# Sum of squares moved to GpSimd and the feature-major input, in a streaming-encoder block on one core

**Profile.** How to read it: one execution, slowest core, us unless ns; L and a number is a source line. 1 busy time by engine, 2 the same in 40 slices (tenths; PEclk the granted TensorE clock), 3 DMA queues, 4 the chain that set the end, 5 groups by cost and what they waited for, 6 DMA issues and landing times.

```text
span 536.2 us, 8105 instructions
## 1 busy us (share of the span) xinstructions
PE 523.9 (98%) x2769; PEld 449.6 (84%) x2769; DVE 337.5 (63%) x490; ACT 257.7 (48%) x362; POOL 30.2 (6%) x47
## 2 busy tenths in 40 slices
PE   7989999999999999999999999999999999999994
PEld 4889998888888888888888888888888888888883
DVE  5846685656668566568564757557475667556454
ACT  6874654444444344345354535344544445434342
POOL 1004041341000000000000000000000000000000
PEclk9999999999999999999999999999999999999999
DMA  8996976668565665564654554445444575655614
GB/s 287 395 308 189 283 210 213 191 189 271 161 197 190 188 202 188 183 189 154 191 160 159 172 172 163 160 162 188 158 156 156 174 268 187 197 191 174 211 51 156
DMA packets 60550, 104.53 MB, mean 195 GB/s; under 512 B 3408, under 2 KB 45296, under 8 KB 60016
## 3 DMA queue, kind: packets, MB, share of 16 engines
q1 hardware_dynamic: 58944, 98.78, 56.7%
q0 software_dynamic: 1296, 5.01, 3.0%
q10 hardware_dynamic: 288, 0.46, 0.2%
HBM read 101.34 MB, written 2.11 MB: 193 GB/s over the span
## 4 chain that ended last, share of the span: by engine, by line
PE 91%; DMA 4%; DVE 2%; SPq 1%; ACT 1%; issue 1%; DVEq 0%; ACTq 0%
PE acc L426 26%; PE acc L391 15%; PE acc L393 15%; PE acc L392 15%; PE acc L424 12%; DMA v<-x 2%; DMA w_raw<-w_blocks 1%; PE aux L583 1%; PE aux L559 1%; PE aux L471 1%; DVE w_lo L942 1%; PE acc L429 1%; PE aux L587 1%; PE aux L562 1%; PE aux L572 1%
## 5 line engine op out<-in xcount | busy, mean ns | idle before, releaser
L942 DVE TENSOR_TENSOR w_lo<-w_raw,w_hi 128x1024 fp32r<-128x1024 f32 x172 | 212.9, 1240 | 171.0 <-ACT w_hi L683 169.9
L683 ACT ACTIVATE w_hi<-w_raw 128x1024 fp32r<-128x1024 f32 x172 | 182.0, 1059 | 234.6 <-PE acc L393 117.2
L426 PE MATMUL acc<-acts,w_hi 128*128 128x512 f32 (+1 forms) x640 | 215.7, 387 | 0.0
L424 PE MATMUL acc<-acts,w_lo 128*128 128x256 f32 (+1 forms) x600 | 165.6, 276 | 1.3 <-DVE w_lo L942 1.3
L391 PE MATMUL acc<-w_hi,acts 128*128 128x512 f32 x382 | 150.5, 394 | 1.2 <-DVE w_lo L994 0.8
L393 PE MATMUL acc<-w_hi,acts 128*128 128x512 f32 x382 | 148.9, 390 | 0.0
L392 PE MATMUL acc<-w_lo,acts 128*128 128x512 f32 x382 | 148.7, 389 | 0.0
L426 PEld LDWEIGHTS acc<-acts,w_hi 128*128 128x128 f32 x640 | 119.0, 188 | 20.3
L424 PEld LDWEIGHTS acc<-acts,w_lo 128*128 128x128 f32 x600 | 113.3, 189 | 2.5 <-DVE w_lo L942 1.8
L391 PEld LDWEIGHTS acc<-w_hi,acts 128*128 128x128 f32 x382 | 71.7, 188 | 16.5 <-issue 1.5
L393 PEld LDWEIGHTS acc<-w_hi,acts 128*128 128x128 f32 x382 | 71.7, 188 | 15.2
(11 more groups left out here) (152 smaller groups left out, 316.8 us busy)
## 6 DMA issues: line engine op xcount, KB each, us to landing
w_raw<-w_blocks SPq DMA_DIRECT2D x140, 512.0 KB, 3.5
w_raw<-wo_blocks SPq DMA_DIRECT2D x32, 512.0 KB, 4.1
w_raw<-w_blocks SPq DMA_DIRECT2D x8, 256.0 KB, 6.2
v<-x SPq DMA_DIRECT2D x2, 1024.0 KB, 10.4
v<-x POOLq DMA_DIRECT2D x1, 2048.0 KB, 8.9
qk<-xT SPq DMA_DIRECT2D x7, 256.0 KB, 6.7
o<-ext_dram POOLq DMA_DIRECT2D x1, 1024.0 KB, 9.0
fgain<-final_gain POOLq DMA_DIRECT2D x1, 1024.0 KB, 8.2
```

The source lines that it names most:

```text
L424: nc.tensor.matmul(acc[:, bank:bank + n], w_lo4[:, u % RING, q, c], a_hi[:, k, tokens], start=False, stop=False)
L426: last = nc.tensor.matmul(whole, w_hi4[:, u % RING, q, c], acts[:, k, :, tokens], start=(k == 0), stop=(k == KT - 1))
L683: nc.scalar.activation(flat(w_hi[:, s, :, :]), w_raw[:, s, :], ACT.Copy).then_inc(hi_done, 1)
L942: nc.vector.tensor_tensor(flat(w_lo[:, s, :, :]), w_raw[:, s, :], flat(w_hi[:, s, :, :]).bitcast(f32), ALU.subtract).then_inc(lo_done, 1)
```

**Old kernel.**

| | us |
|---|---|
| median of 3 runs (537.28 to 537.75) | 537.65 |
| the profiled execution | 538.01 |
| its span in the profile | 536.2 |
| TensorE busy (98% of the span) | 523.9 |
| VectorE busy (63%) | 337.5 |
| ScalarE busy (48%) | 257.7 |
| GpSimd busy (6%) | 30.2 |

**Reference program.**

```python
def rms_norm(x, g):
    xf = x.astype(jnp.float32)
    y = xf * lax.rsqrt(jnp.mean(xf * xf, axis=-1, keepdims=True) + EPS)
    return (y * g.astype(jnp.float32)).astype(x.dtype)

for l in range(DEPTH):
    h = rms_norm(x, norm_gain[l])
    proj = jnp.einsum('btd,de->bte', h, w_in[l])
    qa, ka, va, ga, qb, kb, vb, gb, qi, ki, wi = jnp.split(proj, offsets, axis=-1)
    out_a = chunked_relpos_attention(heads(qa, H_A), heads(ka, H_A), heads(va, H_A), rel_bias[l])
    out_b = dsa_sparse_attention(heads(qb, H_B), heads(kb, H_B), heads(vb, H_B),
                                 qi.reshape(B, T, IDX_H, IDX_D), ki, wi, slopes)
    ya = out_a.reshape(B, T, D_A) * jax.nn.silu(ga)
    yb = out_b.reshape(B, T, D_B) * jax.nn.silu(gb)
    y = jnp.concatenate([ya, yb], axis=-1)
    x = x + jnp.einsum('bte,ed->btd', y, w_out[l])
return rms_norm(x, final_gain)
```

**Change tried.** The squares are taken from the feature-major slices in `xT_land` by GpSimd, unit by unit as they land: one multiply per unit, one add into `x_sum` for all but the first, and one last add of the two halves. Two matmuls with ones, after the first feature unit, give the sums along the free axis (`aux[2]`) and per token (`aux[3]`); VectorE and ScalarE make `rk` and `rstd` from them. The early token-major load, the squares on ScalarE and the diagonal matmuls go. The gain vector is loaded first on ScalarE's queue instead of GpSimd's; the narrow weights are split earlier on ScalarE and VectorE. On TensorE two matmuls with zeros (`keep_warm`) are added in the head, and the first two units run each product as soon as its own operand is ready. Declarations are left out of the diff.

```diff
@@ -236,6 +234,7 @@
         v_flat = v[:, :, :, :].rearrange("p b m c -> p (b m c)")
         o_flat = o[:, :, :, :].rearrange("p b m c -> p (b m c)")
+        x_square, x_sum = o_flat[:, 0:UK * T], o_flat[:, UK * T:2 * UK * T]
         bias_back = o_flat[:, D:2 * D].rearrange("p (h k) -> p h k", h=HEADS)
@@ -298,8 +297,6 @@
                 sp.wait_ge(lo_done, UNITS + (u - RING + 1))
                 load_features(u, w_blocks[0, :, :, :].rearrange("u p c -> p u c"))
-                if 1 <= u < 1 + TM:
-                    sp.dma_start(x_nat[:, u - 1, :], x[:, u - 1, :]).then_inc(x_landed[u - 1], 16)
 
@@ -334,8 +331,6 @@
         @block.gpsimd
         def _(pool):
-            pool.dma_start(gain[:, :], norm_gain).then_inc(gain_landed, 16)
-            pool.dma_start(bias_ext[:, 0:2 * MAX_REL + 1], rel_bias).then_inc(row_landed, 16)
             nc.gpsimd.memset(ident[:, :], 0.0).then_inc(cleared, 1)
@@ -346,6 +341,21 @@
             nc.gpsimd.iota(dist[:, :], pattern=[[-1, T]], base=P, channel_multiplier=1,
                            allow_small_or_imprecise_dtypes=True).then_inc(patterned, 1)
+            pool.dma_start(bias_ext[:, 0:2 * MAX_REL + 1], rel_bias).then_inc(row_landed, 16)
+
+            pool.wait_ge(xT0_landed, 16)
+            for u in range(UNITS):
+                pool.wait_ge(xT_landed[u], 16)
+                x_pair = flat(xT_land[:, UK * u:UK * u + UK, :])
+                if u == 0:
+                    nc.gpsimd.tensor_tensor(x_sum, x_pair, x_pair, ALU.mult).then_inc(summed, 1)
+                else:
+                    pool.wait_ge(summed, u)
+                    nc.gpsimd.tensor_tensor(x_square, x_pair, x_pair, ALU.mult).then_inc(squared, 1)
+                    pool.wait_ge(squared, u)
+                    nc.gpsimd.tensor_tensor(x_sum, x_sum, x_square, ALU.add).then_inc(summed, 1)
+            pool.wait_ge(summed, UNITS)
+            nc.gpsimd.tensor_tensor(x_sum[:, 0:T], x_sum[:, 0:T], x_sum[:, T:2 * T], ALU.add).then_inc(summed, 1)
 
@@ -367,7 +377,6 @@
             split_q(0)
             pool.wait_ge(ext_stored, 16)
-            pool.wait_ge(ssq_done, TM)
             windows = bass.AP(tensor=ext_dram.tensor, offset=ext_dram.offset + 1,
@@ -436,11 +445,16 @@
                                  start=True, stop=True)
 
+            def keep_warm():
+
+                nc.tensor.matmul(acc[:, 2 * CB:2 * CB + T], ki_bd[:, 0, 0:P], ki_bd[:, 1, :], start=True, stop=True)
+
             def first_k(a, w, start):
                 for m in range(TM):
                     nc.tensor.matmul(acc[:, m * CB:m * CB + CB], a[:, 0, m * P:m * P + P], w[:, 0, 0, :],
                                      start=start, stop=False)
 
+            keep_warm()
             pe.wait_ge(a0_done, 1)
@@ -448,11 +462,27 @@
             pe.wait_ge(half_lo, 1)
             first_k(a_hi, w_lo, False)
-            for u in range(HALVED):
+            keep_warm()
+
+            def early_k(k, a, w):
+                for m in range(TM):
+                    last = nc.tensor.matmul(acc[:, m * CB:m * CB + CB], a[:, k, m * P:m * P + P],
+                                            w[:, k // UK, k % UK, :], start=False, stop=False)
+                return last
+
+            for k in range(1, 2 * UK):
+                pe.wait_ge(ahi_done, k)
+                pe.wait_ge((half_hi, hi_done)[k % UK], k // UK + 1)
+                early_k(k, a_hi, w_hi)
+                pe.wait_ge(alo_done, k + 1)
+                early_k(k, a_lo, w_hi)
+                pe.wait_ge((half_lo, lo_done)[k % UK], k // UK + 1)
+                last = early_k(k, a_hi, w_lo)
+                if k % UK == UK - 1:
+                    last.then_inc(mm_done, 1)
+            for u in range(2, HALVED):
                 for kk in range(UK):
                     k = u * UK + kk
-                    if k == 0:
-                        continue
                     pe.wait_ge(alo_done, k + 1)
@@ -462,7 +492,14 @@
                 pe.wait_ge(alo_done, UK * u + UK)
                 unit(0, u)
-            for u in range(4):
+            feature_unit(1, 0, 1, CHUNK)
+            pe.wait_ge(cleared, 3 + HEADS)
+            pe.wait_ge(summed, UNITS + 1)
+            nc.tensor.matmul(aux[2][:, 0:T], ones_mat[:, :], x_sum[:, 0:T], start=True, stop=True)
+            for m in range(TM):
+                last = nc.tensor.matmul(aux[3][:, m:m + 1], x_sum[:, m * P:m * P + P], ones[:, :], start=True, stop=True)
+            last.then_inc(ssq_made, 1)
+            for u in range(1, 4):
                 feature_unit(1, u, 1, CHUNK)
@@ -487,11 +524,6 @@
                 last = nc.tensor.transpose(aux[0][:, m * P:m * P + P], ki_nat[:, m, :], ident[:, :])
             last.then_inc(kit_done, 1)
-            pe.wait_ge(cleared, 3 + HEADS)
-            pe.wait_ge(rk_cols_done, 2)
-            for m in range(TM):
-                nc.tensor.matmul(aux[2 + m][:, 0:P], ones_mat[:, :], rk_cols[:, m, :],
-                                 start=True, stop=True).then_inc(rk_made, 1)
 
@@ -697,6 +729,7 @@
                 nc.scalar.activation(low[:, half, :, 0:n], parts[:, :, n:2 * n], ACT.Copy).then_inc(low_out, 1)
 
+            act.dma_start(gain[:, :], norm_gain).then_inc(gain_landed, 16)
             act.dma_start(xT_land[:, 0, :], xT[:, 0, :]).then_inc(xT0_landed, 16)
@@ -724,20 +757,17 @@
             nc.scalar.preload_act_table(ACT.Sqrt)
             split_hi(0, 8)
-            split_hi(0, 9)
-            for m in range(TM):
-                act.wait_ge(x_landed[m], 16)
-                if m > 0:
-                    act.wait_ge(ssq_done, m)
-                nc.scalar.activation(o_flat[:, 0:D], x_nat[:, m, :], ACT.Square,
-                                     accum_out=ssq[:, m:m + 1]).then_inc(ssq_done, 1)
-                split_hi(0, 10 + m)
             act.wait_ge(nw_landed, 16)
             nc.scalar.activation(flat(nw_hi[:, :, :]), nw_raw[:, :], ACT.Copy).then_inc(nhi_done, 1)
-            act.wait_ge(var_done, 1)
+            split_hi(0, 9)
+            split_hi(0, 10)
+            split_hi(0, 11)
+            act.wait_ge(aux_read[2], 1)
+            nc.scalar.activation(rk[:, :], rk[:, :], ACT.Sqrt).then_inc(std_done, 1)
+            act.wait_ge(aux_read[3], 1)
             nc.scalar.activation(rstd[:, :], ssq[:, :], ACT.Sqrt).then_inc(std_done, 1)
+            nc.scalar.preload_act_table(ACT.Exp)
             split_hi(0, 12)
-            nc.scalar.preload_act_table(ACT.Exp)
             split_hi(0, 13)
@@ -755,9 +785,6 @@
             nc.scalar.activation(ki_both[rows[0], :], ki_bd[rows[0], 0, :], ACT.Copy).then_inc(kboth_done, 1)
             split_hi(0, 19)
-            for m in range(TM):
-                act.wait_ge(rk_made, m + 1)
-                nc.scalar.activation(rk[:, m * P:m * P + P], aux[2 + m][:, 0:P], ACT.Copy).then_inc(aux_read[2 + m], 1)
             features_low(1, 1, 1, QT)
@@ -1013,27 +1040,30 @@
                                            ALU.max).then_inc(pen_step, 1)
 
-            for c in range(8, 12):
-                split_lo(0, c)
-            dve.wait_ge(ssq_done, 2)
-            nc.vector.tensor_scalar(ssq[:, :], ssq[:, :], 1.0 / D, EPS, ALU.mult, ALU.add).then_inc(var_done, 1)
+            split_lo(0, 8)
+            dve.wait_ge(nhi_done, 1)
+            nc.vector.tensor_tensor(flat(nw_lo[:, :, :]), nw_raw[:, :], flat(nw_hi[:, :, :]).bitcast(f32),
+                                    ALU.subtract).then_inc(nlo_done, 1)
+            split_lo(0, 9)
+            split_lo(0, 10)
+            dve.wait_ge(ssq_made, 1)
+            nc.vector.tensor_scalar(rk[:, :], aux[2][:, 0:T], 1.0 / D, EPS, ALU.mult, ALU.add).then_inc(aux_read[2], 1)
+            nc.vector.tensor_scalar(ssq[:, :], aux[3][:, 0:TM], 1.0 / D, EPS, ALU.mult,
+                                    ALU.add).then_inc(aux_read[3], 1)
+            split_lo(0, 11)
             dve.wait_ge(std_done, 1)
+            nc.vector.reciprocal(rk[:, :], rk[:, :]).then_inc(rk_made, 1)
+            dve.wait_ge(std_done, 2)
             nc.vector.reciprocal(rstd[:, :], rstd[:, :]).then_inc(rstd_done, 1)
             dve.wait_ge(rstd_done, 1)
             nc.vector.tensor_scalar(half_rstd[:, :], rstd[:, :], 0.5, None, ALU.mult).then_inc(rstd_done, 1)
             nc.vector.tensor_scalar(q_rate[:, :], rstd[:, :], QK_SCALE, None, ALU.mult).then_inc(rated, 1)
             nc.vector.scalar_tensor_tensor(idx_rate[:, :], rstd[:, :], IDX_SCALE, rstd[:, :], ALU.mult,
                                            ALU.mult).then_inc(rated, 1)
-            for m in range(TM):
-                nc.vector.tensor_scalar(rk_cols[:, m, :], ident[:, :], rstd[:, m:m + 1], None,
-                                        ALU.mult).then_inc(rk_cols_done, 1)
             dve.wait_ge(rated, 2)
             nc.vector.reciprocal(q_unit[:, :], q_rate[:, :]).then_inc(rated, 1)
             for h in range(2):
                 nc.vector.tensor_copy(idx_rate0[rows[h], :], idx_rate[CHUNK:P, 0:1]).then_inc(rated, 1)
```

(14 more changed lines are left out.)

**Outcome.** New time over old: 1.017, so slower.

| | us |
|---|---|
| before, median of 4 runs (537.25 to 537.75) | 537.46 |
| after, median of 4 runs (545.89 to 547.67) | 546.23 |
| ratio, 95% interval | 1.017 (1.0157 to 1.0183) |
| span in the profile, before and after | 536.2 and 545.9 |
| GpSimd busy, before and after | 30.2 and 57.7 |

A forecast was written before the change was run, and what follows sets the result against it. TensorE was taken as the bound, busy 523.9 of 536.2 us. The sum was 537.65 - 2.6 (gain) + 6 (wait for the sum and slowed VectorE) = 541.0 us, within 534.8 to 546.0.

The forecast's parts named there:

- what the contention costs VectorE: In the head, VectorE slowed by GpSimd's operations beside it was put at about 0.5 us more.
- The single pair of rows that was read: From the profile before: a GpSimd operation took 1.89 us while VectorE's own took 1.60, against its mean of 1.24.
- The stand for the sum: After the first feature unit, TensorE was to wait 5 to 6 us for the end of GpSimd's chain.
- the 36 us forecast: End of GpSimd's chain in the head: some 28 us of operations, ending near 36 us.
- the row that was read: Start of GpSimd's chain, read from the profile before: the second feature-major input slice landing near 7.5 us.
- 1.8 forecast with the gaps: GpSimd's pace in the chain: 1.7 us per operation of 512 columns, with 0.1 us between two.
- The gain: Won on TensorE: about 2.0 us from two waits removed and 0.6 us in the head, 2.6 us taken off.
- The two stalls of TensorE: Waits of 1.35 and 0.61 us behind the token-major load and its squares on ScalarE, both to go, about 2.0 us.
- the 0.6 us forecast for the head: First two units' products start before the low weights are ready (a 0.49 us wait), gain vector earlier: 0.6 us won.
- the load of 2 MB: The load that goes; the prediction said TensorE did not itself wait for it.

**Why the prediction had the direction and not the cause.**

**The main cause.** GpSimd's squares and adds in the head stretch VectorE's operations, so the low parts of the weights and activations (the remainders that VectorE makes, needed by two of TensorE's three products) come late and TensorE starves in the first block: it starts the fifth of that block's eight units 12.0 us late, and the kernel takes 546.23 us instead of 537.46. It is shown by the chain of GpSimd operations put alone into the kernel before, with nobody waiting for its result: 547.37 us, ratio 1.0177 (1.0158 to 1.0197). The whole change with fourteen of the sixteen GpSimd operations left out takes 535.74 us, 0.9966 (0.9952 to 0.9981) of before.

**The step that failed: what the contention costs VectorE.** The prediction saw that the two engines slow each other, with GpSimd at 1.89 us and VectorE at 1.60 us side by side, but put down 0.5 us for VectorE in the head, without working it out. It measured 12.0 us at the fifth unit, and 10.5 us of the whole time (546.23 us against 535.74 without the fourteen operations). Two operations of VectorE serve one slice of 128 weight rows; undisturbed they start 0.4 and 0.6 us apart, 1.0 us together. Beside the chain a slice takes 2.88 us, and TensorE uses one up in 1.36 us (six matmuls, one every 0.227 us). So VectorE went from ahead of TensorE to setting its pace. The comparison that was missing is of these rates: 1.88 us more for each of some six and a half slices is 12.2 us. VectorE also starts 0.3 us later, its first scaling and a copy take 0.8 and 1.1 us more, and some 1.6 us that it had spent waiting are used up: 12.8 us by this estimate, and measured it starts the fifth unit's low weights 12.3 us late (28.48 us against 16.15). The single pair of rows that was read showed VectorE's long operation of 1024 columns, stretched only by 0.36 us; the short operations of the head are stretched far more, from 0.48 to 1.51 and from 0.69 to 1.52 us.

**The stand for the sum did not happen.** The prediction had TensorE stand 5 to 6 us at the matmul with the sum. The sum was ready at 36.07 us, near the 36 us forecast, but TensorE, late by then, came at 43.12 us and waited for nothing. That the end of the chain fell near its forecast was luck. It began at 5.16 us instead of 7.5: the row that was read, at 7.52 us, is ScalarE's work on the third slice, and GpSimd waits for the second only. Its fifteen long operations took 22.5 us, 1.5 us each against 1.8 forecast with the gaps, so that they were done at 27.69 us. The last and shortest operation then took 8.30 us. With the chain moved behind VectorE's work the stand does come, 15.3 us, and the kernel takes 553.65 us.

**The gain was of the right kind and too large.** The two stalls of TensorE, 1.35 us for the fourth feature unit's low weights and 0.61 us for the narrow weights, are gone, as forecast. With the chain cut down the change gains 1.7 us instead of 2.6: of the 0.6 us forecast for the head, the first block gave 0.2 (it ended at 28.50 us against 28.74). The first multiply on GpSimd stretches VectorE's first operation from 0.35 to 1.16 us there, and TensorE starts 0.65 us later; but that is not the reason, since with the whole chain held back TensorE started 0.18 us earlier than before and the first block ended at 28.62 us. In that run the first four matmuls took 2.27 us instead of 1.24; why is open. The gain leaves nothing for the load of 2 MB beyond the two stalls.

**The sum.** Slower was right, and the time lies just above the range (546.23 against 546.0). The terms measured are -1.7 us for the rest of the change and 10.5 us for GpSimd's chain, together 8.8; forecast were -2.6, 5 to 6 for the wait and 0.5 for VectorE. That the predicted 541.0 came so near is luck, two misses that partly cancel: a wait of 5 to 6 us that was not there, and a slowdown of 0.5 us that was 10.5.

**The mechanism.** The trace of the changed kernel shows the operations of the two engines nearly one after the other, not side by side at half speed. Alone, VectorE's two operations of a slice take 1.0 us from start to start, and GpSimd's multiply and add 1.04 and 1.26 us, 3.3 us in all; in step they fill 2.88 us. At half speed VectorE's slice would take about 2.0 us, by that same 1.0. A VectorE operation of 0.69 us that started at 10.67 us, behind a multiply that ran from 10.61 to 11.65, ended at 12.19; the next one, of 0.48 us, started at 12.12 beside an add that ended at 13.34, and ended at 13.63. It is not the data: the same chain on a tile that nobody else touched took 547.47 us with the same stretched operations. ScalarE's head operations of 256 and 512 columns kept their 0.49 to 0.51 and 0.61 to 0.64 us. That the engines share a port was not itself measured. The Trainium skill says, in "SBUF — State Buffer", section "SBUF: two separate sides", that VectorE and GpSimd share one port pair as an exclusive lock that whichever starts first holds for a whole instruction, taken also by VectorE operations with two SBUF inputs against a GpSimd operation that reads SBUF, while ScalarE and TensorE never wait there. The rows above agree with a lock, with ScalarE's even lengths, and with who starts first: the VectorE operation at 7.38 us, ahead of a multiply at 7.52, kept its 0.48 us, and the multiply took 1.23. GpSimd's last operation does not fit the order of starts: it is recorded from 27.77 us and took 8.30 us, while VectorE operations that started later, as one at 28.48 us, ran at their usual length (1.21 us); there the measurement decides.

**What to carry to other kernels.**

Work given to GpSimd is not free because GpSimd is idle: where VectorE feeds the bound engine, add the GpSimd operations' own lengths to VectorE's time as an estimate from above (here 2.30 us a slice, of which VectorE lost 1.88), and compare the new rate per tile with the rate at which TensorE uses tiles up. Do that for the stretch in which both run, since VectorE's share over the whole span (63% here) hides a head in which it has nothing to spare. And ask first which engine will be late when a new wait is added: the wait costs nothing if TensorE is held up earlier.

**What the runs showed of the hardware that was not expected.**

- GpSimd can be kept out for long. Its last operation, 256 columns, took 0.72 us with VectorE idle and 8.30 us beside a dense run of VectorE operations in the changed kernel, and 8.30 and 8.31 us with the chain alone, on the input and on its own tile. Why the two took turns before that and not then is open.

```profile
27.77 8.30 POOL L358 TENSOR_TENSOR o<-o 128x256 f32<-128x256 f32 x1
...
28.48 1.21 DVE L969 TENSOR_TENSOR w_lo<-w_raw,w_hi 128x1024 fp32r<-128x1024 f32 x1
```

- Operations of VectorE on one tile of data were stretched too, in the changed kernel: a copy of 8x127 from 0.21 to 1.29 us, a scaling of 128x256 from 0.35 to 1.16 us. Its memsets were not: with the chain held back, one of 256 columns kept 0.27 us beside GpSimd's first multiply.
- After TensorE had stood 2.23 us before 18.09 us in the changed kernel, its granted clock was 0.57 of full between 18 and 20 us, a mix of 1.2 and 2.4 GHz. That cost little, as VectorE set the pace there: six matmuls 0.43 us apart are 2.6 us, still less than VectorE's 2.88. After the stand of 15.3 us, with the chain held back, the clock stayed at 0.50 (1.2 GHz) until past 51 us, and matmul pairs came every 0.54 us instead of 0.29.
